# Stick-breaking attention steps on TensorE: the output product of the preceding item moved ahead of the running sums of the next

## What was changed

In each step of PE's loop the output product of the preceding item now stands directly behind the first filler product, ahead of `stick_cum(p)`; before, it stood behind the second filler. Behind the loop `stick_out(7, 4)` stands ahead of `stick_cum(8)`. The counts on which each piece waits are as they were. Nothing else is touched.

```diff
             for p_ in range(2, LAST):
                 stick_z(p_ + 1)
                 ret_product(2 * p_ - 2)
+                if p_ == 5:
+                    stick_out_sample(4, 2)
+                else:
+                    stick_out(p_ - 1, (0, 0, 0, 1, 1, 2, 3, 3)[p_])
                 stick_cum(p_)
                 ret_product(2 * p_ - 1)
-                if p_ == 5:
-                    stick_out_sample(4, 2)
-                else:
-                    stick_out(p_ - 1, (0, 0, 0, 1, 1, 2, 3, 3)[p_])
             ret_product(14)
+            stick_out(LAST - 1, 4)
             stick_cum(LAST)
-            stick_out(LAST - 1, 4)
             ret_product(15)
```

More of the change, by code:

```diff
@@ L964, in _ @@
                 ret_product(2 * p_ - 2)
-                stick_cum(p_)
-                ret_product(2 * p_ - 1)
                 if p_ == 5:
@@ L970, in _ @@
                     stick_out(p_ - 1, (0, 0, 0, 1, 1, 2, 3, 3)[p_])
+                stick_cum(p_)
+                ret_product(2 * p_ - 1)
             ret_product(14)
+            stick_out(LAST - 1, 4)
             stick_cum(LAST)
-            stick_out(LAST - 1, 4)
             ret_product(15)
```

## What the kernel has to compute

```python
def stick_breaking(q, k, v, q_pos, k_pos):
    z = jnp.einsum('bqhd,bkhd->bhqk', q, k).astype(F32) * (q.shape[-1] ** -0.5)
    mask = k_pos[None, :] < q_pos[:, None]
    log_1mb = jnp.where(mask, jax.nn.log_sigmoid(-z), 0.0)
    later = lax.cumsum(log_1mb, axis=3, reverse=True) - log_1mb
    w = jnp.where(mask, jnp.exp(jax.nn.log_sigmoid(z) + later), 0.0)
    return jnp.einsum('bhqk,bkhd->bqhd', w, v.astype(F32))
```

## The kernel as it stood

| | us |
|---|---|
| median of 3 runs | 2196.88 |
| lowest, highest | 2196.63, 2198.2 |
| profiled execution | 2197.95 |
| its span | 2196.2 |
| PE busy in the span | 2170.6 (99%) |
| DVE, ACT, POOL busy | 1034.8, 367.7, 1177.4 |
| mean granted PE clock | 0.996 of full speed |

### One profiled run, no edit

How to read it: one execution, slowest core, us unless ns; L and a number is a source line. 1 busy time by engine, 2 the same in 40 slices (tenths; PEclk the granted TensorE clock), 3 DMA queues, 4 the chain that set the end, 5 groups by cost and what they waited for, 6 DMA issues and landing times.

```text
span 2196.2 us, 41093 instructions
## 1 busy us (share of the span) xinstructions
PE 2170.6 (99%) x17503; PEld 2132.2 (97%) x17503; DVE 1034.8 (47%) x1115; ACT 367.7 (17%) x549; POOL 1177.4 (54%) x646
## 2 busy tenths in 40 slices
PE   9999999999999999999999999999999999999998
PEld 8999999999889999999999999999998799999997
DVE  5440445524856442244654314454976574413433
ACT  3100001121474110000121000011322431100001
POOL 5565666553315556566556655565532266655563
PEclk9999999999999999999999999999999999999999
DMA  4222222222112222122232212222210222222221
GB/s 177 95 98 72 88 94 88 80 97 77 54 45 83 78 101 98 70 84 105 76 115 95 105 58 95 89 93 101 83 59 30 84 97 95 91 91 77 81 108 52
DMA packets 31466, 190.03 MB, mean 87 GB/s; under 512 B 3872, under 2 KB 6432, under 8 KB 12832
## 3 DMA queue, kind: packets, MB, share of 16 engines
q1 hardware_dynamic: 23904, 173.15, 21.7%
q10 hardware_dynamic: 7488, 15.82, 2.0%
HBM read 181.46 MB, written 7.50 MB: 86 GB/s over the span
## 4 chain that ended last, share of the span: by engine, by line
PE 95%; DVE 3%; ACT 2%; issue 1%; DMA 0%; ACTq 0%; DVEq 0%
PE ps L443 80%; PE ps L456 7%; PE ps L500 1%; PE ps L1132 1%; PE ps L1178 0%; PE ps L725 0%; PE ps L1158 0%; DVE u L1599 0%; DVE ssum L1610 0%; PE ps L799 0%; PE ps L1094 0%; PE ps L630 0%; PE ps L1062 0%; DVE rsq L1815 0%; PE ps L838 0%
## 5 line engine op out<-in xcount | busy, mean ns | idle before, releaser
L443 PE MATMUL ps<-u,wh 128*128 128x272 f32 x6240 | 1041.8, 288 | 0.5 <-DVE tg L1643 0.5
L443 PEld LDWEIGHTS ps<-u,wh 128*128 128x128 f32 x6240 | 884.2, 188 | 2.2 <-issue 1.6
L413 POOL TENSOR_SCALAR wh<-wraw 128x1024 fp32r<-128x1024 f32 (+2 forms) x320 | 347.1, 1085 | 961.4 <-PE ps L443 704.5
L415 POOL TENSOR_TENSOR wl<-wraw,wh 128x1024 fp32r<-128x1024 f32 (+2 forms) x320 | 828.3, 2588 | 26.7
L443 PE MATMUL ps<-u,wl 128*128 128x272 f32 x3120 | 644.3, 288 | 0.0
L443 PE MATMUL ps<-a,wh 128*128 128x272 f32 x3028 | 504.5, 288 | 0.0
L443 PEld LDWEIGHTS ps<-u,wl 128*128 128x128 f32 x3120 | 486.5, 188 | 0.0
L443 PEld LDWEIGHTS ps<-a,wh 128*128 128x128 f32 x3028 | 429.0, 188 | 0.3 <-issue 0.3
L1643 DVE TENSOR_TENSOR tg<-ps,rstd 128x544 f32<-128x544 f32 x190 | 137.7, 725 | 589.2 <-PE ps L443 586.1
L443 PE MATMUL ps<-a,wl 128*128 128x272 f32 x1514 | 312.6, 288 | 0.0
L1295 ACT ACTIVATE sil<-tg 128x544 f32<-128x544 f32 x88 | 58.1, 660 | 1161.2 <-DVE tg L1643 1161.2
(11 more groups left out here) (294 smaller groups left out, 1320.4 us busy)
## 6 DMA issues: line engine op xcount, KB each, us to landing
wraw<-in_wf_in SPq DMA_DIRECT2D x87, 1024.0 KB, 4.8
wraw<-in_wf_out SPq DMA_DIRECT2D x32, 1408.0 KB, 5.9
wraw<-in_w_ab SPq DMA_DIRECT2D x12, 1024.0 KB, 4.8
wraw<-in_w_cd SPq DMA_DIRECT2D x10, 1024.0 KB, 4.8
wraw<-in_w_abo SPq DMA_DIRECT2D x8, 512.0 KB, 3.2
wraw<-in_w_cdo SPq DMA_DIRECT2D x8, 512.0 KB, 3.3
out_y<-yout ACTq DMA_DIRECT2D x16, 136.0 KB, 1.9
bt<-in_bias ACTq DMA_DIRECT2D x1, 2048.0 KB, 8.0
```

The costliest lines, as they stand in the source:

```text
L413: nc.gpsimd.tensor_scalar(wh[:, s, to], raw, 1.0, 1.0, ALU.mult, ALU.mult).then_inc(w_high, 1)
L415: nc.gpsimd.tensor_tensor(wl[:, s, to], raw, wh[:, s, to].bitcast(F32), ALU.subtract).then_inc(w_split[s], 1)
L443: last = nc.tensor.matmul(bank(b0 + 2 * s + half, 0, HT), w[:, s, k * P:(k + 1) * P], act_t[:, k0 + k, part, half * HT:(half + 1) * HT], s ...
```

## Expected

PE was taken to bound the kernel, busy 2170.6 of 2196.2 us. Waiting of +4.2 and two clock falls of +3.0 sum to +7.2 us, moving the median 2196.88 to 2204.1 us, range 2199.2 to 2206.6.

## Measured

The edit hardly moved the run time (+0.33%).

| | before | changed |
|---|---|---|
| median, us | 2198.20 (7 runs) | 2204.88 (7 runs) |
| lowest, highest | 2196.63, 2199.22 | 2203.14, 2208.87 |
| profiled execution, its span | 2197.95, 2196.2 | 2206.01, 2204.2 |

The ratio is 1.0033, with a 95% interval of 1.0024 to 1.0043: some 7 us slower (6.7 by the medians). Measured again beside the experiments, the changed kernel stood at 1.0044 (1.0027 to 1.0060).

The account below looks back on a forecast made before the run.

Parts of the forecast that it names:

- Nothing is won: Stick passes: PE's waits of 3.2 us cap any gain, and the 2.0 us on ACT's exponential are not recovered; faster, chance 0.02.
- the sign: Sign of being wrong: shrinking waits ahead of L815 and L799; the sample's scores' wait was to stay 0.77 us.
- The split is held by the filler for 4.0 us: On DVE, the split ends 4.0 us behind the odd filler's end in every pass where the filler holds DVE.
- The three waits: PE waits for bank 6's copy: 2.0 us at the sample's output, 1.2 in pass 6, 3.1 at stick_out(7).
- Where they are absorbed: Pass 6: ACT's old wait of 1.24 us absorbs the new 1.2, so lateness stays about +2.1 us.
- The sum of the waiting, +4.2: From the passes to the next stage: last output ends at 680.35 against 676.18, +4.2 us from waits alone.
- The clock, +3.0: PE's clock falls behind the 2.0 us and 3.1 us waits, 1.5 us each, 3.0 together; both falls, chance 0.43.
- The rival of one fall only: Only one of the two waits brings a clock fall: +5.7 us, 2202.6 us; chance 0.28.
- The reading by which only long idle gaps bring a fall: Skill page's other reading for PE's clock: no fall, the waits alone cost, +4.2 us, 2201.1; no fall, chance 0.12.
- rival of late running sums: Rival cause tested in the experiments: running sums 1.25 us later each pass reach ACT late, delaying weights and scores; no chance given.
- DVE not held: Filler of pass 4 ends before stick_log(5), so the split isn't delayed: sample's output waits 0.7 us, +2.0 in all; chance 0.11.

Follow-up runs that it names:

- split-first kernel: Changed kernel with DVE's stick_split ahead of the odd ret_add in passes 4 and 5, PE's order the same; ratio 1.0015 to the kernel before.
- two kernels with the waits filled: Changed kernel plus needless matmuls ahead of the sample's output (18) and stick_out(7) (28), starting their region anew or adding to it; both 1.0020 to the kernel before.
- repeated run: The changed kernel itself, unaltered, measured and traced once more beside the experiments; ratio 1.0044 to the kernel before, median 2209.06 us.
- sample-only kernel: Against the kernel before, only the sample's output in pass 5 goes ahead of the running sums; one execution, stretch 70.25 us, no ratio.
- tail only: Against the kernel before, only stick_out(7) behind the loop goes ahead of stick_cum(8), the passes keep the old order; ratio 1.0001.

## Review

### Why the prediction was right, point by point

**The time.** 2204.1 us was forecast and 2204.88 measured, slower by more than 0.2%, inside the range. The forecast started from 2196.88, the median of three; with seven it is 2198.20, so the change itself was +6.7 where +7.2 was forecast, and the near hit of the time is in part luck.

**Nothing is won.** Right. ACT's wait ahead of the sample's scores is 0.58 us where it was 0.77, and `stick_z(4)` starts at 615.44 where it started at 615.42; only the shares around it moved. The forecast had that wait unchanged and named its shrinking as a sign of being wrong: the sign came, but in the changed order PE only arrives 0.2 us later at that wait, and the scores start no earlier. The start is the thing to watch, not the wait.

**The split is held by the filler for 4.0 us.** Right, and shown by the split-first kernel. The filler of pass 4 ends at 637.7 and the split at 641.75. The addition and the meeting with POOL are both in it: the second half takes 2.46 us here (2.43 in the kernel before, where it met POOL too) and 1.49 in the split-first kernel.

**The three waits.** 2.0, 1.2 and 3.1 forecast, 1.99, 1.18 and 3.07 measured. The 0.6 us ahead of `ret_product(14)` fit the tail's steps, though the forecast doesn't name them.

**Where they are absorbed.** Right for pass 6: from `stick_z(7)` to `stick_z(8)` it takes 9.97 us (652.84 to 662.81) against 9.84, with the new wait in place of ACT's.

**The sum of the waiting, +4.2.** Somewhat low. In the two kernels with the waits filled and no fall the stretch takes 74.4 us, of which about 0.3 are the matmuls' own excess; the kernel before without its fall would take 69.3. That is +4.7 to +4.8. Of what is missing, 0.2 us each lie in pass 4 and pass 5 (9.89 from `stick_z(5)` to `stick_z(6)` against 9.70; 12.33 from `stick_z(6)` to `stick_z(7)` in the repeated run, against 10.11 + 2.0) and the rest in pass 6 and the tail. In pass 4 nothing waits, and there it is 0.1 us ahead of the output (3.46 from the scores to it, where 3.37 led to the running sums) and 0.1 in the running sums behind it (3.48 where they took 3.38): the forecast took the steps between groups from groups of another kind.

**The clock, +3.0.** Right in kind, right in the sum by chance. The forecast had a fall of one size at two places. In the profiled execution the first was twice as long (6.8 us of low clock; `stick_z(6)` to `stick_z(7)` took 15.13 us against the 12.33 of the repeated run without it, so it cost 2.8), the second as forecast (3.4 us of low clock; from the start of `stick_out(7)` to the next stage 8.07 us against 6.49 in the filled kernel, so 1.6), and the fall that the kernel before had in the second layer was gone. In the repeated run only the second was there, and it was the long one. So the span grew by 8.0 in place of 7.2: 9.4 in the stretch, 1.4 given back at 1657. Of that the clock has +3.2: 2.8 and 1.6, 0.2 more than before at the sample's scores, less the 1.4. The rival of one fall only is what that second trace shows. The reading by which only long idle gaps bring a fall, and none was to come here, did not hold: the clock fell behind the wait of 1.99 us, and behind the sample's scores with 0.6 to 0.8 us of idling. At a wait in the tail of 2.6 us and more it fell in all four traces; behind the 2.0 us ahead of the sample's output in two of three; behind a wait of 1.65 in none of two.

**What the rival of late running sums would need** is gone with the split-first kernel. **DVE not held** (+2.0) is what the sample-only kernel makes of one pass, with the 0.7 us that were forecast for it. In the changed kernel it was less close than the forecast thought: in pass 4 DVE idled for 1.31 us on the filler.

**What stays open.** Why the tail alone costs 2.8 us in the trace and 0.2 (between 2.2 less and 2.4 more) in time. Which executions of one kernel get a fall at a given place. And why the repeated measurement has a median 4.2 us higher than the first, where that of the kernel before is 2.4 us higher.

### What to carry to other kernels

On engines that run in order, a piece moved ahead also moves what it overtakes to a later place, and whoever is queued behind *that* on another engine. Here the output's own move cost 0.7 us, and the filler's, which held DVE's split behind its addition, 1.3. Before moving a consumer ahead, compare the slack of its release (the copy of bank 6 was 3.7 us early) with what it overtakes (4.4 us).

A wait on TensorE of 2 us or more is to be priced above its length: where the clock fell behind it, that took another 1.4 to 2.8 us. Whether it falls varies from execution to execution, here and in stages that the change doesn't touch, so a difference of a few us in 2200 needs the waits of a trace beside the times.

### What the runs showed of the hardware

- The clock fell with PE counted as busy: at the sample's scores (0.6 to 0.8 us of idling, then 3.9 us of narrow matmuls) in three of the ten traces, in two of them as the scores ended, in the third (tail only) 2.3 us after they began; in the seven others the same place kept full clock.
- How often it fell went with the length of the wait. Over all ten traces, the kernel's end left out: at waits of 2.6 to 3.1 us in four of four, of 1.9 to 2.5 us in five of eight, of 1.5 to 1.8 us in none of five.
- The stretches of low clock, the kernel's end left out, came in two lengths alone, 3.4 us (14 times) or 6.8 us (three times). Where the cost can be read, it was 1.3 to 1.6 us (seven times) and 2.7 to 2.8 us.
- What a fall costs depends on the cover: the one at 620 cost 1.3 us in the kernel before (`stick_z(4)` to `stick_z(5)`, 12.16 us with it and 10.86 in the sample-only kernel without) and 1.5 us in the changed one (12.38 and 10.86 in its repeated run). In the old order 0.2 us of it fills idling that is there without the fall, ahead of `stick_z(5)`.
- Where POOL's L415 meets the second half of DVE's split, which reads two SBUF inputs, the split ends 1.34 us after POOL does (640.05 against 638.71): 1.49 us alone, 2.43 to 2.46 in every trace where they meet. POOL's instruction takes 1.72 us there and 1.27 elsewhere. The Trainium skill (SBUF — State Buffer, section Who interferes with whom) describes it as an exclusive lock on a shared port pair, by which one of the two is blocked for the whole instruction of the other; these rows agree for DVE, to 0.15 us.
- Which of the two comes first can differ between executions that are alike to 0.03 us up to there: DVE's two copies (L1927, at 562 to 564) took 1.02 us in seven traces and 3.29 in three, and in these three PE waited 2.45 us for DVE some 9 us later.
